# Hybrid decoder trunk on one core: compressed-branch sums rearranged, mLSTM running maximum brought to all partitions by a transfer

**Profile.** The page is one execution under the profiler, slowest core; times in us unless marked ns, Lnnn a source line. Parts: engine busy times, 40 slices in busy tenths (PEclk is TensorE's granted clock), DMA queues, the critical chain, the costliest instruction groups (busy, mean ns, idle before and its releaser), DMA issues.

```text
span 1590.4 us, 19984 instructions
## 1 busy us (share of the span) xinstructions
PE 1385.8 (87%) x7666; PEld 879.5 (55%) x7666; DVE 611.3 (38%) x1558; ACT 405.0 (25%) x821; POOL 146.9 (9%) x158
## 2 busy tenths in 40 slices
PE   4999999889895799888479999998898949998883
PEld 3655757767544455555255557576674535554441
DVE  1255427587514122111232643367864152221113
ACT  2231232356322111111123221423562221111110
POOL 0000000000000233222100000000000002332221
PEclk9899898798896899999888998987989959999996
DMA  6110312000445799999721202110006168999994
GB/s 212 53 54 28 109 52 80 0 1 1 145 177 226 281 417 418 419 416 418 300 58 34 75 28 106 54 54 1 1 1 241 80 267 336 416 418 417 419 393 188
DMA packets 80622, 294.11 MB, mean 185 GB/s; under 512 B 24024, under 2 KB 34520, under 8 KB 53008
## 3 DMA queue, kind: packets, MB, share of 16 engines
q1 hardware_dynamic: 69328, 276.01, 44.1%
q0 software_dynamic: 11200, 16.83, 2.9%
HBM read 288.58 MB, written 24.12 MB: 197 GB/s over the span
## 4 chain that ended last, share of the span: by engine, by line
PE 79%; DVE 7%; DMA 5%; issue 5%; SPq 2%; ACT 1%; POOLq 0%; DVEq 0%; POOL 0%; ACTq 0%
PE bank L605 17%; PE bank L867 15%; PE bank L608 8%; PE bank L965 7%; PE bank L851 7%; DMA area<-moe_w_up 4%; PE bank L676 3%; PE bank L661 3%; PE bank L839 2%; PE bank L732 2%; PE bank L670 2%; PE bank L711 2%; PE bank L589 1%; PE bank L883 1%; DVE area L1309 1%
## 5 line engine op out<-in xcount | busy, mean ns | idle before, releaser
L867 PE MATMUL bank<-area 128*64 128x256 f32 x2176 | 273.5, 408 | 39.3 <-issue 34.6
L605 PE MATMUL bank<-area 128*128 128x256 f32 (+3 forms) x896 | 276.7, 472 | 2.3 <-DVE area L1285 2.3
L867 PEld LDWEIGHTS bank<-area 128*64 128x64 f32 x2176 | 174.7, 147 | 115.9 <-issue 48.9
L605 PEld LDWEIGHTS bank<-area 128*128 128x128 f32 x896 | 182.5, 206 | 86.3 <-issue 61.1
L1309 DVE TENSOR_TENSOR area<-bank,C 128x512 f32<-128x512 f32 x70 | 48.5, 692 | 345.5 <-PE bank L839 345.5
L851 PE MATMUL bank<-area 128*64 128x512 f32 x544 | 131.7, 605 | 1.5 <-DVE area L1856 1.5
L608 PE MATMUL bank<-area 128*128 128x512 f32 x288 | 130.6, 611 | 0.0
L965 PE MATMUL bank<-area 128*128 128x512 f32 x256 | 111.2, 593 | 2.6 <-DVE area L1285 2.6
L1102 ACT ACTIVATE area<-bank 64x256 f32<-64x256 f32 x68 | 25.7, 378 | 310.8 <-PE bank L867 310.8
L1004 POOL DMA_INDIRECT area<-h_rows,area x68 | 69.6, 1023 | 289.4 <-PE bank L839 238.1
L985 POOL MEMSET area<- 128x1024 f32 x2 | 1.9, 952 | 993.1 <-PE bank L796 993.1
(11 more groups left out here) (279 smaller groups left out, 1542.4 us busy)
## 6 DMA issues: line engine op xcount, KB each, us to landing
area<-moe_w_gate SPq DMA_DIRECT2D x68, 1024.0 KB
area<-moe_w_up SPq DMA_DIRECT2D x68, 1024.0 KB
area<-moe_w_down SPq DMA_DIRECT2D x68, 1024.0 KB, 27.8
area<-w_in SPq DMA_DIRECT2D x8, 2048.0 KB, 8.1
area<-w_out SPq DMA_DIRECT2D x4, 2048.0 KB, 8.0
area<-y_rows SPq DMA_DIRECT2D x8, 1024.0 KB, 7.9
area<-w_in SPq DMA_DIRECT2D x4, 1040.0 KB, 5.2
area<-alibi SPq DMA_DIRECT2D x2, 2048.0 KB, 8.0
```

Of the source, the lines that this page charges most:

```text
L605: last = pe.matmul(t[:, 0:n], hT[:, k, c * P:(c + 1) * P], w[:, k, a:a + n], start=(k == 0), stop=(k == KD - 1))
L867: last = pe.matmul(psum[2 + u][SLOTS * j:SLOTS * (j + 1), 0:FF], hgT[:, u, k % 4, SLOTS * (k // 4):SLOTS * (k // 4 + 1)], wgu[i][:, j, k, ...
```

**Timings so far.**

| | before |
|---|---|
| time, median of 3 runs | 1593.77 us (1593.23 to 1594.39) |
| the profiled execution, its own time | 1592.32 us |
| its span in the profile | 1590.4 us |
| mean granted TensorE clock | 0.896 of full speed |
| busy: TensorE, its weight loads | 1385.8 us (87%), 879.5 us (55%) |
| busy: VectorE, ScalarE, GpSimd | 611.3 us (38%), 405.0 us (25%), 146.9 us (9%) |

**Task.**

```python
def compress(t, j):
    blocks = t[:, cmp_idx] + cmp_pos[j]          # 31 blocks of 32 tokens x 64, stride 16
    hdn = gelu(blocks.reshape(B, n_cmp, CMP_LEN * d) @ cmp_w1[j])   # 2048 x 64
    return hdn @ cmp_w2[j]                        # 64 x 64
```

```python
log_d = where(causal, g[t] - g[s] + li[s], NEG_INF)
m_t = maximum(g + m, max_s log_d)
w_intra = (q . k) * exp(log_d - m_t)
```

**Change tried.**

1. **Position term.** TensorE's 32 one-column matmuls a layer go. VectorE instead multiplies all of `w1` by the position columns into `posx` (128 x 2048) and sums over the 16 chunks into `posw` (128 x 2 x 64), in `position_sums`, placed ahead of `compress_inputs`; it waits for `w1` and `w2` to be loaded. TensorE sums `posw` over the partitions with one matmul for each j against a column of ones, after a wait for `pos_sum`.
2. **Column halves.** The 16 key and 16 value matmuls alternate, keys on column half 0 (PSUM partitions 0 to 63), values on column half 1 (64 to 127), in two banks. Everything behind them (`Hd`, `posb`, `w2`) uses the same halves, so `w2` is loaded with two transfers. Both tiles are full only at the end.
3. **The maximum.** The four "mb" matmuls a layer and their bank turns go. On SyncE, after the load of group 7, a wait for `gate_r` stands, then a transfer of the 8 KB of `gM` to `m_rows` in DRAM, a wait for it, and a transfer of `m_rows` to all 128 partitions of `gMb` (1 MB written). `mlstm_weights` waits for it and reads `gMb` in SBUF in place of the PSUM tile.

```diff
         for h in range(HEADS):
-            add("side", (l, "mb", h))
             for s in range(NC):
                 add("side", (l, "ms", h, s))
...
-                        sp.dma_start(w2[0:HD, :, :], d["nsa_cmp_w2"][l].rearrange("j k m -> k j m")) \
-                            .then_inc(s["w1_in"], 16)
+                        for j in range(2):
+                            sp.dma_start(w2[HD * j:HD * (j + 1), j, :], d["nsa_cmp_w2"][l, j]).then_inc(s["w1_in"], 16)
+                    if n == 7:
+                        sp.wait_ge(s["gate_r"], l + 1)
+                        sp.dma_start(m_rows, gM[:, :]).then_inc(s["m_out"], 16)
+                        sp.wait_ge(s["m_out"], 16 * (l + 1))
+                        sp.dma_start(gMb[:, :, :], m_rows.rearrange("(o h) n -> o h n", o=1).to_broadcast([P, HEADS, SEQ])) \
+                            .then_inc(s["m_in"], 16)
...
             def compress_hidden(l):
-                pe.wait_ge(s["w1_in"], 48 * (l + 1))
+                pe.wait_ge(s["w1_in"], 64 * (l + 1))
                 copied(pe, (l, "pt", "kv"))
+                t = [take(pe, (l, "ch", j)) for j in range(2)]
+                for i in range(16):
+                    for j in range(2):
+                        last = pe.matmul(t[j][HD * j:HD * (j + 1), 0:NCMP], w1[:, j, i, :],
+                                         kcT[:, j, 2 * i:2 * i + CMP_STRIDE * (NCMP - 1) + 1:CMP_STRIDE],
+                                         start=(i == 0), stop=(i == 15), tile_position=(0, HD * j))
+                pe.wait_ge(s["pos_sum"], l + 1)
                 for j in range(2):
-                    t = take(pe, (l, "ch", j))
-                    for i in range(16):
-                        pe.matmul(t[0:HD, 0:NCMP], w1[:, j, i, :],
-                                  kcT[:, j, 2 * i:2 * i + CMP_STRIDE * (NCMP - 1) + 1:CMP_STRIDE],
-                                  start=(i == 0), stop=(i == 15))
-                    for i in range(16):
-                        last = pe.matmul(t[0:HD, NCMP:NCMP + 1], w1[:, j, i, :],
-                                         C[:, C_POS + 16 * j + i:C_POS + 16 * j + i + 1],
-                                         start=(i == 0), stop=(i == 15))
-                    filled(last, (l, "ch", j))
+                    filled(pe.matmul(t[j][HD * j:HD * (j + 1), NCMP:NCMP + 1], posw[:, j, :],
+                                     K[:, K_IOTA + PER_GROUP - 1:K_IOTA + PER_GROUP], start=True, stop=True,
+                                     tile_position=(0, HD * j)), (l, "ch", j))
...
             def mlstm_scores(l, h):
                 o = 64 * (h % 2)
-                t = take(pe, (l, "mb", h))
-                filled(pe.matmul(t[:, :], ident[0:HEADS, h:h + 1].to_broadcast([HEADS, P]), gM[:, :],
-                                 start=True, stop=True), (l, "mb", h))
...
+            def position_sums(l):
+                dve.wait_ge(s["w1_in"], 64 * (l + 1))
+                then(mul(posx, w1, C[:, C_POS:C_POS + 32].rearrange("p (j i o) -> p j i o", j=2, o=1)
+                         .to_broadcast([P, 2, 16, HD])))
+                dve.tensor_reduce(posw[:, :, :], posx.rearrange("p j i m -> p j m i"), AX.X, ALU.add) \
+                    .then_inc(s["pos_sum"], 1)
...
             def mlstm_weights(l, h):
-                mb = ready(dve, (l, "mb", h))
+                dve.wait_ge(s["m_in"], 16 * (l + 1))
...
-                    ins = dve.tensor_scalar(D[:, c % 2, 0:n], mb[:, c * P:SEQ], gcol[:, 0, c, h:h + 1], 0.0,
-                                            ALU.subtract, ALU.max)
-                    if c < NC - 1:
-                        ins.then_inc(s["md"], 1)
-                    else:
-                        release(ins, (l, "mb", h))
+                    dve.tensor_scalar(D[:, c % 2, 0:n], gMb[:, h, c * P:SEQ], gcol[:, 0, c, h:h + 1], 0.0,
+                                      ALU.subtract, ALU.max).then_inc(s["md"], 1)
...
                 lower_bound_exponents(l)
+                position_sums(l)
                 compress_inputs(l)
```

More of the change, by code:

```diff
@@ L250, in build @@
         gA, gM, gMt = (area(a, [SEQ])[0:HEADS, :] for a in (37968, 38480, 34896))
+        gMb = area(25680, [HEADS, SEQ])
+        posx = area(35920, [2, 16, HD])
         Vm = area(21584, [NC, HEADS, HD + 1])
@@ L344, in build @@
         oblk8 = small(2 * NC, EXPERTS)
+        posw = oblk8[:, HEADS:2 * HEADS, :].rearrange("p (j a) b -> p j (a b)", j=2)
         assert at_st[0] <= ST
-        names = """wr_ready hg_zero rows_scale h2_ready h2_out sel_ready ob_ready route_ready x_new const_in par_in w1_in bias_in wr_in out_done
+        names = """pos_sum m_out m_in wr_ready hg_zero rows_scale h2_ready h2_out sel_ready ob_ready route_ready x_new const_in par_in w1_in bias_in wr_in out_done
             act_own dve_own ss mean root h_ready qkn_ready ck_n cs_x cs_e cs_p mixed gsig exp_done
@@ L362, in build @@
         h_rows = nc.dram_tensor("h_rows", (2 * SEQ, 512), F32, kind="Internal").ap()
+        m_rows = nc.dram_tensor("m_rows", (HEADS, SEQ), F32, kind="Internal").ap()
         y_rows = nc.dram_tensor("y_rows", (4 * SEQ, 512), F32, kind="Internal").ap()
@@ L630, in compress_out @@
                     copied(pe, (l, "ch", j))
-                    filled(pe.matmul(t[0:NCMP, 0:HD], Hd[0:HD, j, :], w2[0:HD, j, :], start=True, stop=True),
+                    filled(pe.matmul(t[0:NCMP, 0:HD], Hd[HD * j:HD * (j + 1), j, :], w2[HD * j:HD * (j + 1), j, :], start=True, stop=True),
                            (l, "cc", j))
@@ L1129, in _ @@
                     t = ready(act, (l, "ch", j))
-                    sc.then(act.activation(posb[0:HD, j:j + 1], t[0:HD, NCMP:NCMP + 1], ACT.Copy))
-                    release(act.activation(Hd[0:HD, j, :], t[0:HD, 0:NCMP], ACT.Gelu_apprx_tanh,
-                                           bias=posb[0:HD, j:j + 1]), (l, "ch", j))
+                    r = slice(HD * j, HD * (j + 1))
+                    sc.then(act.activation(posb[r, j:j + 1], t[r, NCMP:NCMP + 1], ACT.Copy))
+                    release(act.activation(Hd[r, j, :], t[r, 0:NCMP], ACT.Gelu_apprx_tanh, bias=posb[r, j:j + 1]),
+                            (l, "ch", j))
                 act.wait_ge(s["hF"], l + 1)
@@ L1200, in head @@
                         n = SEQ - c * P
-                        if c < NC - 1:
-                            act.wait_ge(s["md"], 3 * (HEADS * l + h) + c + 1)
-                        else:
-                            copied(act, (l, "mb", h))
+                        act.wait_ge(s["md"], NC * HEADS * l + i + 1)
                         if i >= 2:
```

**Effect.** Faster: a run takes 3.1% less time than it did.

The median of 4 runs is 1544.59 us (1542.59 to 1548.84), against 1594.08 us (1593.23 to 1594.54, 4 runs) before: a ratio of 0.969, with a 95% interval of 0.968 to 0.971. The forecast was 1561.6 us, with 1573 and 1554 as the ends of the range. So 49.5 us were won where 32.2 were expected. The profiled execution of the changed kernel took 1548.84 us with a span of 1547.0; it is the slowest of the four.

The account below looks back on a forecast made before the run. TensorE's chain was taken to bound the changed stages. Savings of 18.0 + 4.3 + 8.2 + 1.7 = 32.2 us took the profiled 1592.32 us to 1560.1; with 1.45 for the median, 1561.6 us, range 1554 to 1573.

Parts of the forecast that it names:

- What bounds the kernel: Layer 0, 28 to 302 us: TensorE bounds projections, HGRN2 levels and mLSTM heads; its longest wait is 1.1 us.
- rival engine: HGRN2 levels: an engine other than TensorE comes last and the change doesn't bring what it takes out; chance 0.03.
- The compressed branch: Key and value compression on TensorE: 10.9 and 11.1 us fall to 2.0 a layer, saving 18.0 us (13.6 without overlap).
- the pace of L756: Existing small paired matmuls at 27.5 ns each, taken for the new column-half pairs; 68 take 1.9 us, 2.0 allowed.
- The rival of no overlap: Column halves don't overlap: 4.2 us a layer for keys and values, clock falls too, 22.7 us saved, 1571.1 us; chance 0.17.
- The clock behind it: Projection after the key and value compression: no clock fall, so 1.4 + 2.9 = 4.3 us come back.
- The position term on VectorE: Product and sum ahead of the key copies: 4.6 us, at most 7, covered by 12 us of wait, so no cost.
- The maximum's transfers: SyncE's write to DRAM and broadcast before the mLSTM heads: landing at 237 to 242, needed at 242.37, so hidden.
- The rivals of a late maximum: Broadcast for the heads lands a little late (1575 us, chance 0.08) or far too late and slower (1620 us, 0.04).
- The "mb" matmuls: mLSTM heads on TensorE: removing the selector matmuls, 0.96 or 1.05 us a head, takes 8.2 us off the chain.
- The clock in the heads: mLSTM heads: shorter small work saves one half-speed stretch in all, 1.7 us, between nothing and 6.8.
- The listed signs: Expected profile: 2 us of pairs, full clock through the following projection (13.9 us), VectorE sums covered, no selector matmuls, no late broadcast.

**Why the prediction was wrong, point by point.**

- *What bounds the kernel.* Right. TensorE's longest wait from 28 us to the end of the heads is still 1.1 us, and no rival engine came last there. The medians gained 49.5 of the 50.3 us taken off its chain, the profiled execution 43.5.
- *The compressed branch.* Forecast 18.0 us; from L627's start to the projection's it is now 2.08 us in either layer, so 10.88 + 11.13 - 4.16 = 17.9. The choice between the pace of L756 and today's was right: 31 ns a piece. The run with the halves one after the other showed that the choice carried less than it seemed, 3.3 of 17.9 us. The rest came from halving the instructions and from the low clock in the branch before, where the second half of its instructions took 3.46 + 3.37 us against 1.99 + 2.07 for the first, 2.8 us in layer 0. The rival of no overlap is out. The prediction read the Trainium skill ("TensorEngine Tiling (Array Packing)", "Performance Considerations") as speaking against the pairing. That reading was off: the same section gives two column tiles for weights of 64 columns, which is what was done here, and the trace agrees, 31 ns against 57. It also says that one column takes as long as 60, and the 29 and 31 ns at one column and at 31 are close to that.
- *The clock behind it.* Forecast no fall and 4.3 us back; 15.32 + 16.74 - 2 x 13.93 = 4.2. The number was right, the reason looser than the text had it: the clock held behind 3.7 us of small work in one run, and behind 3.8 in another it fell in one layer and held in the other.
- *The position term on VectorE.* Costed at nothing, and it was. The strided sum took 3.71 us instead of 2.29, within the bound, under 14.4 us of cover left.
- *The maximum's transfers.* Forecast a landing at 237 to 242 with a need at 242.4, measured 226.3 with a need at 233.8; all lies 8.5 us earlier than in the kernel before, so the landing is at 234.8 by the prediction's times. Both ends were too cautious: the 8 KB took 1.4 us against 2.4 to 4.7, and the broadcast 4.7 us, no longer than the same size of weights, against 5.3 to 8. The rivals of a late maximum are out. What lateness would cost was measured by moving it: the slack of about 3 us was right (7.8 us of added wait on VectorE became 4.5 us on TensorE), its price was not. I had counted the wait alone.
- *The "mb" matmuls.* Forecast 8.2 us for their own time; the run with 128 rows in their place puts it at 51.6 - 47.8 = 3.8 us a layer, 7.6 in all, or 8.2 by their rows in the kernel before. Right as their own time.
- *The clock in the heads.* This is the step that failed. I wrote that the shorter small work "may avoid or move this stretch" in head 0, that heads 1 to 3 stayed long, and took "one stretch saved in all, 1.7 us, between nothing and 6.8". It was 28.2 - 8.2 = 20.0 us, every stretch in both layers. I had treated the small instructions as alike and counted their time. The runs with 4 and with 128 rows, and the kernel before with its selector widened to 128 rows, show that 1 us of a matmul with 4 rows in a head is what brought the clock down, and that the same microsecond with 128 rows doesn't. With 20.0 in that place the prediction's own sum is 17.9 + 4.2 + 8.2 + 20.0 = 50.3, and 1592.3 - 50.3 + 1.45 would have been 1543.5 us against 1544.6 measured. That it comes so close is partly luck, as the last paragraph of this section shows.
- *What the profile would show.* The listed signs all came, except that the text looked for the clock only in the compressed branch. Within the step that failed, the upper bound of 6.8 was the real fault: the trace of the kernel before has the clock at 0.83 in the heads, about 20 us of low clock in each layer, worth 10 us a layer. The 6.8 are four stretches of 1.7 us, but there is one in each of the eight heads, and the second and fourth head of layer 0 lost 3.3 us each. A bound for "how much the clock may give back" was there to be read, and I cut it without a row.

The profiled execution gained 43.5 us, not 49.5, and 6.8 less than the 50.3 read from its own stages. By stretch its HGRN2 updates with the projection behind them show 19.1 us at 0.91 in layer 0, where the kernel before has 17.5 at 1.00, and the attention of layer 0 has 120.7 us against 117.3: 5.0 of the 6.8. Neither holds an instruction that was changed. The same variation is in the runs above, and the cause of where a stretch at 0.50 falls in such stages stays open.

**What to carry to other kernels.**

When the clock is below full in a stage, price the whole of what it costs there as the upper bound of any edit in that stage, before asking what the removed instructions cost. Look for matmuls that use few rows of the array: here sixteen that took 8 us cost another 20 through the matmuls behind them, and giving them all 128 rows, with zeros in them, removed that cost without removing the matmuls. A wait of TensorE of 4.5 us ahead of small matmuls cost about twice its length here, so a transfer that feeds such a stage is worth issuing early even where its own lateness looks cheap.

**What the runs showed of the hardware.**

- A matmul with 4 rows of weights and 512 columns counts as busy in the profile for its full time, yet with it the clock went to 0.50 in the heads, 0.83 on average; with 128 rows it stayed at 1.00. Weights and data of mostly zeros in 128 rows kept it at 1.00 as well. The gate columns ahead of them have 4 rows too and take 0.58 us; they stand in all these kernels, also where the clock held. The Trainium skill, "TensorE: Matmul & The Clock Gate", section "Part 1: The HAM clock gate", says that the clock is set by how busy the PE has been recently. In these runs the engine's busy time doesn't tell the two cases apart: it is 100% of the heads both at 0.83 and at 1.00.
- Two column halves of 128 x 64 weights overlap in alternation: 31 ns an instruction at 31 columns and 29 at one column, against 57 ns at 31 columns with one half after the other.
- 8 KB written to DRAM took 1.4 us to its semaphore when nothing else was in flight, and 4.9 us when a load of 1 MB had been issued just before it. A broadcast of 8 KB to 128 partitions landed in 4.7 us, a plain load of 1 MB beside it in 5.4.
- A VectorE sum over 16 values that lie 256 bytes apart took 3.71 us for 2048 elements a partition, against 2.29 for one over neighbours. The two also differ in how many sums they write, 128 and 64, and no run takes that apart.
